# Product-key top-k of a decoder layer: the first part of each block cut into one head and one head

## The chip, the cores and the metric

The kernel runs on one core of a Trainium2 chip. The metric is device time in microseconds (us) of one execution; the median of several runs is compared. A core has a matrix engine (PE, whose weight loads are listed as PEld), a vector engine (DVE), a scalar engine (ACT), GpSimd (POOL), a queue engine (SP) and 16 DMA engines that all of them share.

## The reference, cut to what matters

One layer: a mixer (sliding-window attention and gated DeltaNet) with a LayerNorm behind it, and then PEER, a feed-forward layer that picks single-neuron experts by product keys. For a block of 128 tokens:

```python
q = (xb @ w_query).reshape(L, PEER_HEADS, 2, PEER_QUERY_DIM // 2)          # 8 heads, two halves each
s = jnp.einsum('lhpd,hpkd->lhpk', q, sub_keys)                             # 128 scores per half
vals, idx = lax.top_k(s, K)                                                # K = 16
cand = (vals[..., 0, :, None] + vals[..., 1, None, :]).reshape(L, PEER_HEADS, K * K)
cidx = (idx[..., 0, :, None] * PEER_N_KEYS + idx[..., 1, None, :]).reshape(L, PEER_HEADS, K * K)
best, pos = lax.top_k(cand, K)
expert = jnp.take_along_axis(cidx, pos, axis=-1)
gate = jax.nn.softmax(best, axis=-1)
u, v = expert_u[expert], expert_v[expert]                                  # rows of 1024
h = jax.nn.gelu(jnp.einsum('ld,lhkd->lhk', xb, u), approximate=False)
return jnp.einsum('lhk,lhkd->ld', (h * gate).astype(xb.dtype), v)
```

There are 1024 tokens, 1024 channels and 16384 experts, all in float32. Each token fetches 8 heads x 16 experts = 128 rows of u and v, 8 KB each: 1.07 GB of the 1.24 GB that the kernel reads.

## The kernel before, in words

The tokens go in 8 blocks of 128. For each block n the program runs `mix(n)`: convolution and attention, DeltaNet, output projection, first LayerNorm (its result is x1), queries, key scores and the top-k that gives the expert indices. Every engine has its own instruction stream, written out by hand for all blocks, and waits on semaphores of the others.

The experts' work is spread over this stream in *pairs*. A block has 128 slots (16 per head), and pair q is its slots 2q and 2q+1, 64 pairs in all. For a slot:

- POOL issues an indirect gather of 1 MB (128 tokens' rows of u and v) into one of ten places of a ring in SBUF (`RING = 10`, L538). The gather of slot j waits until slot j - 10 is added up (`added`), and the first gather of each *part* of slots until DVE has written the part's indices (`staged`).
- DVE takes the dot product of x1 with the row of u (L1809), a custom instruction of 1.22 us.
- ACT makes gelu(h) times the gate and a diagonal matrix of it (L1301 to L1308).
- PE adds the rows of v, weighted, into two PSUM banks (L988; the 8 rows of a pair in the trace). It signals `added`.

Where pairs are worked off is a table. `mark("name")` stands at named places of each engine's stream; `EARLIER` says how many pairs of the block *before* are done at each mark, `OWN` how many of the block's own, at the marks from `top1` on. The own pairs come first in a block's count: pairs 0 to 14 are done at OWN's marks while the block's own top-k is still going on, pairs 15 to 63 at EARLIER's marks in the next block's `mix`. PE stays one pair behind at each mark, so that it doesn't wait for ACT. In EARLIER the last pairs stand so: `shift1` 55, `x1_T` 56, `half_q` 57, `qu0` 58, `top0` 59, `more0` 60, `sel0` 61, `rest0` 62, `pick0` 63.

The first of these marks stand behind the first LayerNorm. Then PE transposes x1 (L623) and makes the queries in eight chunks (`channels_out`, L611), each one head wide, its weights streamed by SP through two chunk buffers (chunks 2 and 5 are kept in SBUF). After two chunks ACT copies the queries (L1255), PE multiplies them with the keys of two heads (four lists of 128 scores, L948), and ACT copies the scores (L1259). DVE's top-k takes *four parts of two heads* (`for i in range(4)`). Each finds the 16 best of its four lists (`sixteen_best`, twice eight: MAX8, FIND_INDEX8, MATCH_REPLACE8), makes 256 candidates per head, finds the 16 best of these, looks up their indices, and writes `expert_used` for 32 slots (L1789), which signals `staged`. The marks `top`, `more`, `sel`, `rest` and `pick` with the part's number stand inside.

After the first part comes the change of blocks, `turn_over`: DVE normalises the gates of heads 0 and 1 (`weights_out`, which needs ACT's exponents), waits for the last add of the block before, reads the sums (L1827), copies the first 32 gates and x1 (L1798), and goes on with part 1, where its first own pair stands. PE's stream then goes on with input projections of the next blocks (`pass_steps`, weights streamed too): six chunks of weights in even blocks, five in odd ones, none in the last.

In block 0 there are no earlier pairs; the ring still holds weights there, and its gathers also wait until PE has used the chunk in their place (`early_place`: the second to seventh place hold streamed query chunks).

Of the kernel before, what the change touches and what calls it, by code (L numbers as in the profile page):

```python
# [28 lines left out]
P = 128  # L29
# [22 lines left out]
PAIRS = SLOTS // 2  # L52
SPAN = P // 2
# [67 lines left out]
def constants():  # L121
# [28 lines left out]
    scale1=1, shift1=1, x1_T=1, half_q=1, qu0=1, top0=1, more0=1, sel0=1, rest0=1, pick0=1,  # L150
# [41 lines left out]
def build(nc, io):  # L192
    ctx = ExitStack()
    with ctx:
# [169 lines left out]
        queries_c = signal("queries_c", 4)  # L364
        key_scores = signal("key_scores", 4)
        key_scores_c = signal("key_scores_c", 4, before=1)
# [13 lines left out]
        staged = signal("staged", 4)  # L380
        stored = signal("stored", 16, before=32)
        DVE_STEPS, ACT_STEPS, LN_STEPS = 94, 6, 7
# [171 lines left out]
        def _(pe):  # L554
# [129 lines left out]
            def pass_steps(n):  # L684

                def step(kind, c, m, b, t):
                    if t < 3 and KINDS[kind][0] == c:
                        if t == 0:
                            pe.wait_ge(xT_in[m % 2], 16 * (n + 1 if m % 2 else m // 2 + 1))
                        elif m == n + 1:  # L690
                            pe.wait_ge(*out_ready.at(n, 0))
                            pe.wait_ge(*key_scores_c.at(n, 4))
# [116 lines left out]
            def mix(n, mark, turn_over, early=False):  # L809
# [123 lines left out]
                def query_chunks(i):  # L933
                    if i >= 2:
                        pe.wait_ge(*queries_c.at(n, i - 1))
                    for c in (2 * i, 2 * i + 1):
                        if c == 1:
                            mark("half_q")
                        b = bank[i % 2]
                        channels_out(n, IN_CHUNKS + OUT_CHUNKS + c, [b[:, (2 * (c % 2) + j) * P:(2 * (c % 2) + j + 1) * P] for j in range(2)], oTv)  # L940

                def score_keys(i):
# [3 lines left out]
                    for j in range(4):  # L946
                        l = 4 * i + j
                        mm = pe.matmul(bank[2][:, j * P:(j + 1) * P], arena[:, (A_QP + i % 2) * 512 + j * P:(A_QP + i % 2) * 512 + (j + 1) * P],  # L948
                                       sk[:, l, :], start=True, stop=True)
# [46 lines left out]
            def second_norm_rows(n):  # L996

                pe.wait_ge(*key_scores_c.at(n, 4))
# [22 lines left out]
        def _(act):  # L1021
# [178 lines left out]
            def mix(n, mark):  # L1200
# [52 lines left out]
                def queries_out(i):  # L1253
                    act.wait_ge(*used(IN_CHUNKS + OUT_CHUNKS + 2 * i + 1, n))
                    act.copy(tile(A_QP + i % 2), bank[i % 2][:, :]).then_inc(queries_c.sem, 1)  # L1255

                def key_scores_out(i):
                    act.wait_ge(*key_scores.at(n, i + 1))
                    act.copy(tile(A_S + i), bank[2][:, :]).then_inc(key_scores_c.sem, 1)  # L1259
# [5 lines left out]
                mark("half_q")  # L1265
# [78 lines left out]
        def _(dve):  # L1344
# [282 lines left out]
            def mix(n, mark, turn_over):  # L1627
# [102 lines left out]
                mark("half_q")  # L1730
                mark("qu0")
                for i in range(4):
                    dve.wait_ge(*key_scores_c.at(n, i + 1))
                    then(n, sixteen_best(n, best_v, best_i, [arena[:, A_S * 512 + l * KEYS:A_S * 512 + (l + 1) * KEYS] for l in range(4 * i, 4 * i + 4)], 0,
                                         lambda: mark(f"top{i}")))
                    dve.tensor_copy(best_if[:, :], best_i[:, :])
                    mark(f"more{i}")
# [176 lines left out]
```

## Time and profile before

| | |
|---|---|
| median of 3 runs | 3132.76 us (3129.85 to 3139.18) |
| the profiled execution: its span | 3125.8 us |
| around the span (median less span) | 7 us; the profiled execution has no time of its own beside its span |
| PE, DVE, ACT, POOL busy | 76%, 72%, 37%, 38% of the span |
| read from HBM | 1229.21 MB, 395 GB/s over the span |
| gathers | 1024 of 1 MB, 15.3 us from issue to landing (median) |

Busy time is a share of the whole span and tells little here, since the stretches of a block differ; the windows and the timelines below cut it by stretch. A row of a timeline gives start, duration, engine, line, what is written and read, the count of instructions merged, and in brackets how long the engine had stood idle and what ended that.

### The profile page before, as it was taken

What the parts mean: (1) busy time and instruction counts of PE and PEld (TensorE: products, weight loads), DVE (VectorE), ACT (ScalarE), POOL (GpSimd) and SP (SyncE); (2) the same over time, 40 slices, a digit from 0 to 9 for tenths busy, and PEclk for the clock granted to TensorE, in tenths of its full rate; (3) what the DMA queues carried; (4) which work ended last, traced back from release to release, by engine and by line L of the source; (5) the groups of instructions that cost most, each with busy time, mean ns of one, the idle gap of its engine ahead of it and who ended that gap; (6) DMA issues with size and microseconds to landing.
All of it is one profiled execution on the core that took longest, in us unless ns stands there. A gap on an engine that the chain in (4) does not pass through costs nothing.

```text
span 3125.8 us, 37857 instructions
## 1 busy us (share of the span) xinstructions
PE 2377.5 (76%) x11858; PEld 1336.4 (43%) x11858; DVE 2235.4 (72%) x5625; ACT 1142.6 (37%) x3500; POOL 1186.3 (38%) x1028
## 2 busy tenths in 40 slices
PE   8897778868789777887778678886778677775554
PEld 7684435424356343543346343553435334341111
DVE  5387666986579766797668965698657976588544
ACT  4123533344323533335333453325433263322222
POOL 0033442344423444234532444224442335424442
PEclk9998999879899898988989898888988889877777
DMA  8189999999999999999999999999999999989997
GB/s 347 41 335 414 420 419 406 396 418 420 420 405 417 417 420 420 396 405 418 421 419 403 418 420 420 389 390 421 420 420 394 418 419 420 420 352 367 422 421 307
DMA packets 189000, 1235.90 MB, mean 395 GB/s; under 512 B 21752, under 2 KB 21880, under 8 KB 54656
## 3 DMA queue, kind: packets, MB, share of 16 engines
q0 software_dynamic: 147456, 1073.81, 83.3%
q1 hardware_dynamic: 39168, 154.32, 12.5%
q10 hardware_dynamic: 2176, 5.36, 0.4%
q8 instruction: 95, 1.56, 0.2%
q14 instruction: 105, 0.86, 0.1%
HBM read 1229.21 MB, written 4.19 MB: 395 GB/s over the span
## 4 chain that ended last, share of the span: by engine, by line
PE 35%; DVE 31%; DMA 18%; ACT 8%; issue 6%; POOL 2%; DVEq 0%; POOLq 0%; SPq 0%; ACTq 0%
DMA ring<-in_uv,expert_used 17%; PE expert_sum L988 14%; DVE ring L1809 13%; PE bank L611 9%; PE bank L592 2%; ACT diag L1308 2%; PE bank L600 2%; PE bank L618 2%; POOL ring L538 2%; DVE arena L1448 2%; DVE conv L1468 1%; DMA chunk<-in_weights 1%; DVE arena L1463 1%; DVE arena L1457 1%; DVE arena L1455 1%
## 5 line engine op out<-in xcount | busy, mean ns | idle before, releaser
L538 POOL DMA_INDIRECT ring<-in_uv,expert_used x1024 | 1186.1, 1158 | 1903.2 <-PE expert_sum L988 1410.5
L988 PE MATMUL expert_sum<-ring,diag 128*64 128x512 f32 x4096 | 1189.4, 709 | 645.7 <-ACT diag L1308 644.6
L1809 DVE CUSTOM_DVE_ANT_0 ring<-ring,x_pair 128x1024 f32<-128x1024 f32 x1024 | 1224.7, 1222 | 430.8 <-DMA ring<-in_uv,expert_used 426.1
L988 PEld LDWEIGHTS expert_sum<-ring,diag 128*64 128x64 f32 x4096 | 308.6, 154 | 1273.1 <-issue 1258.0
L1301 ACT ACTIVATE h_raw<-h_raw 128x2 f32<-128x2 f32 x512 | 104.2, 204 | 1390.2 <-DVE h_raw L1809 1389.6
L1308 ACT ACTIVATE diag<-const,h_raw 128x64 f32<-128x64 f32 x1024 | 292.7, 332 | 0.5 <-PE expert_sum L988 0.5
L1304 ACT ACTIVATE h_raw<-h_raw,gate_used 128x1 f32<-128x1 f32 x1024 | 245.6, 286 | 16.7
L611 PEld LDWEIGHTS bank<-oT,chunk 128*128 128x128 f32 x1344 | 152.7, 192 | 22.7 <-issue 22.7
L611 PE MATMUL bank<-oT,chunk 128*128 128x128 f32 x1344 | 158.6, 277 | 0.0
L1448 DVE MAX8 arena<-arena 128x8 f32<-128x128 f32 (+1 forms) x384 | 103.7, 325 | 49.7 <-ACT arena L1259 44.5
L600 PE MATMUL bank<-chunk,oT 128*128 128x256 f32 x464 | 110.8, 390 | 0.0
L600 PEld LDWEIGHTS bank<-chunk,oT 128*128 128x128 f32 x464 | 86.2, 192 | 39.1 <-issue 28.4
L611 PEld LDWEIGHTS bank<-o_cat,chunk 128*128 128x128 f32 x768 | 90.7, 197 | 20.0 <-issue 19.0
L1255 ACT COPY arena<-bank 128x512 f32<-128x512 f32 x32 | 18.8, 586 | 211.6 <-PE bank L611 211.6
L611 PE MATMUL bank<-o_cat,chunk 128*128 128x128 f32 x768 | 95.2, 283 | 0.7 <-DMA chunk<-in_weights 0.7
L618 PEld LDWEIGHTS bank<-arena 128*128 128x128 f32 x640 | 76.8, 194 | 41.6 <-issue 38.1
L1301 ACT ACT_TABLE_LOAD x72 | 92.4, 1283 | 2.6 <-DVE h_raw L1809 1.4
L618 PE MATMUL bank<-arena 128*128 128x128 f32 x640 | 86.6, 285 | 2.0 <-ACT arena L1217 0.6
L1809 DVE DVE_READ_ACCUMULATOR2_ANT h_raw<- 128x1 f32 x1024 | 83.1, 81 | 0.0
L592 PE MATMUL bank<-chunk,o_cat 128*128 128x256 f32 x320 | 76.4, 392 | 5.0 <-DMA chunk<-in_weights 4.9
L1468 DVE SCALAR_TENSOR_TENSOR conv<-conv_in,conv_w,conv 128x128 f32<-128x128 f32 x288 | 77.7, 341 | 0.0
L592 PE MATMUL bank<-chunk,xT_even 128*128 128x256 f32 x272 | 70.9, 419 | 7.6 <-DMA chunk<-in_weights 7.6
(275 smaller groups left out, 2686.6 us busy)
## 6 DMA issues: line engine op xcount, KB each, us to landing
chunk<-in_weights SPq DMA_DIRECT2D x228, 512.0 KB, 8.3
ring<-in_weights SPq DMA_DIRECT2D x17, 1024.0 KB, 23.2
ring<-in_uv,expert_used POOLq DMA_INDIRECT x1024, 15.3
chunk<-in_weights SPq DMA_DIRECT2D x4, 1024.0 KB, 20.2
x<-in_x SPq DMA_DIRECT2D x8, 512.0 KB, 14.1
out<-oT ACTq DMA_DIRECT2D x8, 512.0 KB, 9.0
o_cat<-in_xT SPq DMA_DIRECT2D x7, 512.0 KB, 13.8
xT_even<-in_xT SPq DMA_DIRECT2D x4, 512.0 KB, 9.3
```

The costliest lines, as they stand in the source:

```text
L538: pool.indirect_dma_start(out=place(n, j), out_offset=None, in_=io["uv"], in_offset=bass.IndirectOffsetOnAxis(ap=expert_used[:, j:j + 1], ...
L592: mm = pe.matmul(out, act[:, k, :], w[:, k % 4, :], start=(k == 0), stop=(k == KT - 1))
L600: mm = pe.matmul(out, act[:, k, :], w[:, k % 4, :], start=(k == ks[0]), stop=(k == ks[-1]))
L611: mm = pe.matmul(out, w[:, k % 4, i * P:(i + 1) * P], act[:, k, :], start=(k == 0), stop=(k == KT - 1))
L618: mm = pe.matmul(out[:, hs], lhsT[:, hs], rhs[:, hs], start=True, stop=True)
L988: mm = pe.matmul(expert_sum[i][c * SPAN:(c + 1) * SPAN, :], diag[:, (j % DIAGS) * SPAN:(j % DIAGS + 1) * SPAN], place(n, j)[:, D + i * 512 ...
L1301: act.activation(h_raw[:, pair[0]:pair[1] + 1], h_raw[:, pair[0]:pair[1] + 1], ACT.Gelu).then_inc(gelued.sem, 1)
L1304: act.activation(h_raw[:, j:j + 1], h_raw[:, j:j + 1], ACT.Copy, scale=gate_used[:, j:j + 1]).then_inc(weighted.sem, 1)
L1308: act.activation(diag[:, (j % DIAGS) * SPAN:(j % DIAGS + 1) * SPAN], C["halves"], ACT.Copy, scale=h_raw[:, j:j + 1]).then_inc(diag_ready.s ...
L1448: ins = dve.max(values[:, one[part]], one[2])
L1468: stt(out=convo[:, t, :], in0=conv3[n % 2][:, t, k:k + P], scalar=conv_w[:, t * TAPS + k:t * TAPS + k + 1], in1=convo[:, t, :], op0=ALU.mu ...
L1809: dve.tensor_tensor_reduce(u, u, x_pair[:, (j % 2) * D:(j % 2 + 1) * D], 1.0, 0.0, ALU.mult, ALU.add, h_raw[:, j:j + 1]).then_inc(dotted.s ...
```

## The change

The top-k now has five parts. `PICKS` gives the first list and the number of lists of each: one head, one head, then three times two heads. Query copies, key scores, score copies and `staged` follow these parts. The marks of the first two parts are called 0 and H, and the turn of the blocks stands behind part H, that is behind the first two heads as before. The pairs at these marks are set anew.

```diff
+PICKS = ((0, 2), (2, 2), (4, 4), (8, 4), (12, 4))
+PICK_MARKS = ("0", "H", "1", "2", "3")
...
-    scale1=1, shift1=1, x1_T=1, half_q=1, qu0=1, top0=1, more0=1, sel0=1, rest0=1, pick0=1,
+    scale1=1, shift1=1, x1_T=0, qu0=1, top0=0, sel0=1, pick0=1, topH=2, selH=2, pickH=1,
...
 # POOL
-                    if j % PART == 0:
-                        pool.wait_ge(*staged.at(n, 1 + j // PART))
-                        alone(pool)
+                    for i, (l, _) in enumerate(PICKS):
+                        if j == l * TOPK // 2:
+                            pool.wait_ge(*staged.at(n, i + 1))
+                            alone(pool)
...
 # PE
-                query_chunks(0)
+                query_chunk(0)
                 score_keys(0)
                 mark("qu0")
-                query_chunks(1)
+                query_chunk(1)
                 mark("top0")
+                query_chunk(2)
                 score_keys(1)
-                mark("more0")
-                query_chunks(2)
                 mark("sel0")
+                query_chunk(3)
+                query_chunk(4)
+                mark("pick0")
                 score_keys(2)
-                mark("rest0")
-                query_chunks(3)
-                mark("pick0")
+                query_chunk(5)
+                mark("topH")
+                query_chunk(6)
                 score_keys(3)
+                mark("selH")
+                query_chunk(7)
+                mark("pickH")
+                score_keys(4)
                 turn_over(n)
...
 # ACT
-                mark("more0")
+                mark("sel0")
                 queries_out(2)
-                mark("sel0")
+                mark("pick0")
                 key_scores_out(2)
-                mark("rest0")
+                queries_out(3)
+                mark("topH")
+                key_scores_out(3)
+                mark("selH")
                 exponents(1, slice(0, PART))
-                queries_out(3)
-                mark("pick0")
-                key_scores_out(3)
+                queries_out(4)
+                mark("pickH")
+                key_scores_out(4)
...
 # DVE
-                for i in range(4):
+                for i, (l, k) in enumerate(PICKS):
...
-                    by_pair(expert_used[:, i * PART:(i + 1) * PART], pos_hi).then_inc(staged.sem, 1)
-                    mark(f"pick{i}")
-                    if i == 0:
+                    by_pair(expert_used[:, slots], pos_hi[:, 0:wide]).then_inc(staged.sem, 1)
+                    mark(f"pick{name}")
+                    if i == 1:
                         weights_out(n, 1, slice(0, 2))
                         turn_over(n)
```

The pairs now stand: `shift1` 55, `qu0` 56, `sel0` 57, `pick0` 58 (behind the first `staged`), `topH` 59 and 60, `selH` 61 and 62, `pickH` 63.

On PE, from the transposes of x1 on (L623 before, L626 after), where L611 and L614 are query chunks (16 matmuls make one), L948 and L949 key scores, and L988 and L995 adds (4 make a pair). Before:

```order
L623 MATMUL bank<-const,x 128x128 x8
L988 MATMUL expert_sum<-ring,diag 64x512 x4
L611 MATMUL bank<-oT,chunk 128x128 x16
L988 MATMUL expert_sum<-ring,diag 64x512 x4
L611 MATMUL bank<-oT,chunk 128x128 x16
L948 MATMUL bank<-sub_keys,arena 128x128 x4
L988 MATMUL expert_sum<-ring,diag 64x512 x4
L611 MATMUL bank<-oT,kept 128x128 x16
L611 MATMUL bank<-oT,chunk 128x128 x16
L988 MATMUL expert_sum<-ring,diag 64x512 x4
```

And after the change, in the same place:

```order
L626 MATMUL bank<-const,x 128x128 x8
L614 MATMUL bank<-oT,chunk 128x128 x16
L949 MATMUL bank<-sub_keys,arena 128x128 x2
L995 MATMUL expert_sum<-ring,diag 64x512 x4
L614 MATMUL bank<-oT,chunk 128x128 x16
L614 MATMUL bank<-oT,kept 128x128 x16
L949 MATMUL bank<-sub_keys,arena 128x128 x2
L995 MATMUL expert_sum<-ring,diag 64x512 x4
L614 MATMUL bank<-oT,chunk 128x128 x32
L995 MATMUL expert_sum<-ring,diag 64x512 x4
```

The first key scores moved ahead of pair 55's add and behind one chunk instead of two; by the end of the fifth chunk three pairs are added, where it was five.

On DVE, around the writing of the first indices (CAST to `expert_used`), where L1809 and L1824 are dot products (an entry with `ring` each, two make a pair) and L1827 and L1842 read the sums of the block before. Before:

```order
L1765 SCALAR_TENSOR_TENSOR arena<-arena 128x32
L1789 CAST expert_used<-arena 64x16 x4
L1809 ISA ring,h_raw<-ring,x_pair 128x1024
L1809 ISA h_raw 128x1
L1809 ISA ring,h_raw<-ring,x_pair 128x1024
L1809 ISA h_raw 128x1
L1778 TENSOR_REDUCE small<-gate 128x2
L1779 RECIPROCAL small<-small 128x2
L1780 TENSOR_TENSOR gate<-gate,small 128x32
L1827 SCALAR_TENSOR_TENSOR oT<-x_pair,expert_sum 64x512 x4
```

And after the change, the first head's indices and what follows them:

```order
L1780 SCALAR_TENSOR_TENSOR arena<-arena 128x16
L1804 CAST expert_used<-arena 64x8 x4
L1824 ISA ring,h_raw<-ring,x_pair 128x1024
L1824 ISA h_raw 128x1
L1824 ISA ring,h_raw<-ring,x_pair 128x1024
L1824 ISA h_raw 128x1
L1459 MAX arena<-arena 128x8 x2
L1466 MAX_INDEX arena<-arena 128x8 x2
L1468 MATCH_REPLACE arena<-arena 128x128 x2
L1824 ISA ring,h_raw<-ring,x_pair 128x1024
...
```

Behind the first indices there was one pair, and the turn of the blocks; now there are six pairs (58 to 63) and the whole second head in between.

## Rows read from the trace of the kernel before

**Rows 1.** The page's first line.
```profile
span 3125.8 us, 37857 instructions
```

**Rows 2.** Windows (columns: Rows 3): own pairs 2, 3, 7; rest; lines 1302.3:1394.3.
```profile
932.70:1025.10 92.40, 73.76 (x464) 49.41 (x464) 88.13 (x282) 34.88 (x107) 30.56 (x28) 0.90 1.02 418
1302.30:1394.30 92.00, 72.14 (x304) 41.67 (x304) 88.12 (x282) 34.10 (x107) 31.25 (x28) 0.89 1.00 408
2782.10:2871.10 89.00, 46.94 (x122) 12.43 (x124) 85.22 (x273) 24.60 (x83) 29.66 (x28) 0.69 0.95 359
1394.30:1601.10 206.80, 157.69 (x696) 77.11 (x696) 138.71 (x272) 89.69 (x269) 96.99 (x80) 0.87 1.01 419
...
L1809 DVE CUSTOM_DVE_ANT_0 ring<-ring,x_pair 128x1024 f32<-128x1024 f32 x30 | 35.6, 1222 | 0.3
...
L538 POOL DMA_INDIRECT ring<-in_uv,expert_used x28 | 31.3, 1116 | 57.5 <-PE expert_sum L988 52.6 <-issue 4.9
```

**Rows 3.** Windows, turnovers: us, busy PE, PEld, DVE, ACT, POOL, PEclk, DMA, GB/s.
```profile
494.20:564.50 70.30, 59.22 (x384) 40.44 (x384) 50.63 (x149) 19.55 (x63) 20.92 (x21) 0.92 0.97 392
862.20:932.70 70.50, 63.28 (x416) 44.38 (x416) 50.39 (x148) 19.52 (x63) 21.57 (x21) 0.95 1.00 403
1232.30:1302.30 70.00, 58.82 (x384) 40.39 (x384) 50.60 (x150) 19.55 (x63) 21.43 (x21) 0.91 0.97 393
1601.10:1670.90 69.80, 64.17 (x416) 45.67 (x416) 50.52 (x148) 19.55 (x63) 21.65 (x21) 0.93 0.99 401
1970.40:2041.60 71.20, 60.94 (x384) 41.24 (x384) 50.49 (x149) 19.55 (x63) 21.59 (x21) 0.88 0.96 386
2342.10:2413.20 71.10, 60.83 (x384) 41.21 (x384) 50.48 (x148) 19.55 (x63) 21.53 (x21) 0.88 0.97 392
2711.10:2782.10 71.00, 60.91 (x384) 41.21 (x384) 50.45 (x149) 19.56 (x63) 21.58 (x21) 0.88 0.92 377
```

**Rows 4.** Timeline of PE, block 3's turnover: adds of pairs 55, 63, 0; chunk 0.
```profile
1240.35 1.94 PE L988 MATMUL expert_sum<-ring,diag 128*64 128x512 f32 x8
1242.22 3.84 PE L611 MATMUL bank<-oT,chunk 128*128 128x128 f32 x32
...
1290.34 1.94 PE L988 MATMUL expert_sum<-ring,diag 128*64 128x512 f32 x8 [0.32 <-ACT diag L1308]
...
1306.08 3.68 PE L988 MATMUL expert_sum<-ring,diag 128*64 128x512 f32 x8 [10.18 <-ACT diag L1308]
```

**Rows 5.** Timeline of POOL, the same turnover: gathers of pairs 61, 63, 0, 5.
```profile
1248.73 0.94 POOL L538 DMA_INDIRECT ring<-in_uv,expert_used  x1 [2.86 <-PE expert_sum L988]
...
1265.41 1.04 POOL L538 DMA_INDIRECT ring<-in_uv,expert_used  x1 [7.03 <-PE expert_sum L988]
...
1286.18 1.16 POOL L538 DMA_INDIRECT ring<-in_uv,expert_used  x1 [18.50 <-DVE expert_used L1789]
...
1310.54 1.08 POOL L538 DMA_INDIRECT ring<-in_uv,expert_used  x1 [11.40 <-PE expert_sum L988]
```

**Rows 6.** Timeline of DVE, the same turnover: indices of part 0, own dot 0.
```profile
1284.56 0.72 DVE L1789 CAST expert_used<-arena 64x16 uint32<-64x16 f32 x4
...
1302.28 1.22 DVE L1809 CUSTOM_DVE_ANT_0 ring<-ring,x_pair 128x1024 f32<-128x1024 f32 x1
```

**Rows 7.** Timelines of PE, DVE and POOL, block 0's first part and first gathers.
```profile
140.70 7.41 PE L611 MATMUL bank<-oT,ring 128*128 128x128 f32 x64 [0.73 <-ACT oT L1250]
...
150.71 0.87 DVE L1448 MAX8 arena<-arena 128x8 f32<-128x128 f32 x4 [11.89 <-ACT arena L1259]
...
166.97 0.72 DVE L1789 CAST expert_used<-arena 64x16 uint32<-64x16 f32 x4
...
176.34 1.23 DVE L1809 CUSTOM_DVE_ANT_0 ring<-ring,x_pair 128x1024 f32<-128x1024 f32 x1
...
168.66 1.08 POOL L538 DMA_INDIRECT ring<-in_uv,expert_used  x1 [168.21 <-DVE expert_used L1789]
...
184.22 1.69 POOL L538 DMA_INDIRECT ring<-in_uv,expert_used  x1 [2.12 <-PE expert_sum L988]
```

More of the change, by code:

```diff
@@ L363, in build @@
         x1_Tc = signal("x1_Tc", 2)
-        queries_c = signal("queries_c", 4)
-        key_scores = signal("key_scores", 4)
-        key_scores_c = signal("key_scores_c", 4, before=1)
+        queries_c = signal("queries_c", len(PICKS))
+        key_scores = signal("key_scores", len(PICKS))
+        key_scores_c = signal("key_scores_c", len(PICKS), before=1)
         best_sub = signal("best_sub", 2)
@@ L931, in mix, with query_chunk @@
                 pe.wait_ge(*x1_Tc.at(n, 2))
-                def query_chunks(i):
-                    if i >= 2:
+                def query_chunk(c):
+                    i = [l // 2 <= c < (l + k) // 2 for l, k in PICKS].index(True)
+                    at = 2 * c - PICKS[i][0]
+                    if i >= 2 and at == 0:
                         pe.wait_ge(*queries_c.at(n, i - 1))
[L936 to L940, printed above, removed]
+                    channels_out(n, IN_CHUNKS + OUT_CHUNKS + c, [bank[i % 2][:, (at + j) * P:(at + j + 1) * P] for j in range(2)], oTv)
                 def score_keys(i):
@@ L1727, in mix @@
                 mark("x1_T")
-                mark("half_q")
                 mark("qu0")
-                for i in range(4):
+                for i, (l, k) in enumerate(PICKS):
+                    name, heads, wide = PICK_MARKS[i], k // 2, k // 2 * TOPK
+                    slots = slice(l // 2 * TOPK, l // 2 * TOPK + wide)
                     dve.wait_ge(*key_scores_c.at(n, i + 1))
[L1734 to L1737, printed above, removed]
-                    cands = [arena[:, A_CAND * 512 + h * 256:A_CAND * 512 + (h + 1) * 256] for h in range(2)]
+                    then(n, sixteen_best(n, best_v, best_i, [arena[:, A_S * 512 + m * KEYS:A_S * 512 + (m + 1) * KEYS] for m in range(l, l + k)], 0,
+                                         lambda: mark(f"top{name}")))
+                    dve.tensor_copy(best_if[:, 0:k * TOPK], best_i[:, 0:k * TOPK])
+                    if i > 1:
+                        mark(f"more{name}")
+                    cands = [arena[:, A_CAND * 512 + h * 256:A_CAND * 512 + (h + 1) * 256] for h in range(heads)]
                     for h, cd in enumerate(cands):
@@ L1742, in mix @@
                     then(n, ins)
[L1743 to L1745 removed]
+                    then(n, sixteen_best(n, top_v, top_p, cands, 0, lambda: mark(f"sel{name}")))
+                    ins = tt(gt[:, l // 2:l // 2 + heads], tv[:, 0:heads], tv[:, 0:heads, 0:1].to_broadcast([P, heads, TOPK]), ALU.subtract)
+                    if i in (1, 4):
                         ins.then_inc(best_sub.sem, 1)
[L1747 to L1754 removed]
+                    if i > 1:
+                        mark(f"rest{name}")
+                    ts(pos_u[:, 0:wide], top_p[:, 0:wide], 4, None, ALU.logical_shift_right)
+                    then(n, ts(pos_v[:, 0:wide], top_p[:, 0:wide], TOPK - 1, None, ALU.bitwise_and))
+                    dve.tensor_copy(pos_hi[:, 0:wide], pos_u[:, 0:wide])
+                    then(n, dve.tensor_copy(pos_lo[:, 0:wide], pos_v[:, 0:wide]))
+                    hot = [arena[:, at:at + heads * 256].rearrange("p (h k i) -> p h k i", h=heads, k=TOPK)
+                           for at in (A_S * 512 + l * KEYS, A_CAND * 512)]
+                    sides = [(side, h) for side in range(2) for h in range(heads)]
                     for side, h in sides:
```

37 lines of the change are left out of this document (14 added, 23 removed).

## The prediction

> **What bounds the kernel now.** First the page: a span of 3125.8 us on the one core [rows 1]; the median of the three runs is 3132.8, so 7 us lie around the span, and I take my sum from the span and carry it to the median unchanged. Then the windows of busy time, cut at the places where the vector engine (DVE) changes its work. One block of tokens (about 369 us) has three stretches. In the *rest* (from the end of the block's own 15 pairs to the next first LayerNorm) the DMA queues move 419 GB/s [rows 2]; nothing in any window goes above 420, so there the kernel is bound by bytes. In the *turnover* (from the LayerNorm through the queries and the first top-k to the next block's first pair), 70 to 71 us long in all seven, they move 377 to 403 GB/s [rows 3]. In the *own pairs* (first to fifteenth pair of the new block, while the top-k of heads 2 to 7 goes on) they move 408 to 418, and 359 in the last block, which has no weights to fetch [rows 2].
>
> The reader should see what limits each. In the own pairs of block 3 the 30 dot products wait 0.3 us in all, while POOL waits 52.6 us for PE to free ring slots, and DVE is busy 88.1 of 92.0 us [rows 2]: compute sets the pace there, and the DMA keeps up just about. In the turnover PE runs almost without a gap from the transposes to the add of pair 63 (1240.35 to 1292.28), DVE is busy only 50.6 of 70.0 us [rows 3, 4]. There POOL stands 18.5 us, until DVE has written the new block's indices at 1285.28, and only then issues its gather 0, at 1286.18 [rows 5, 6]. That is the gap that the change goes for. Its size: at 420 GB/s the seven turnovers lose (420 minus the rate) / 420 of their length [rows 3], that is 4.7, 2.9, 4.5, 3.2, 5.8, 4.7 and 7.3, together **33 us**. It is all there is to win at them, and 1% of the span.
>
> **The change, part by part.**
>
> *Indices come earlier, in block 0.* Two heads of top-k now take from the first MAX8 at 150.71 to the index casts' end at 167.69, 17.0 us [rows 7]. Nothing runs between, so that is the pure price. The first head alone starts after one query chunk instead of two: PE's 64 matmuls of 7.41 us [rows 7] become 32 of 3.7, and copies and key scores get shorter by 0.9 us together; so at 146.1. Of the 17.0 us I count 13.7 in instructions that come once per list or per head (four lists of MAX8 take 0.87 us [rows 7]) and 3.3 in ones that stay: 6.85 + 3.3 = 10.1 us (bounds: 8.5, all of it halved, and 17.0). Indices at 156.2, gather 0 a microsecond later as now (168.66 after 167.69), at 157.2 instead of 168.66: **11.5 us earlier** (bounds 4.6 and 13).
>
> What is kept of that: the ring has ten slots of 1 MB, 2.5 us each at 420 GB/s. Slots 5 and 6 still hold the last two streamed query chunks, which PE has used near 169.5 and 174.3 (by the prices below), so the sixth and seventh gather come late: 1.2 us of idle queue. The tenth has landed at 186.5, and the eleventh needs pair 0 added. Now that gather starts at 184.22 [rows 7]; after the change the exponents of the first two heads wait on ACT behind the fourth key-score copy (those scores are done only at 170.3), so weights, row copies and dot 0 move from 176.34 [rows 7] to 179.0, and the gather to 187.2, flowing 1.5 us later: 2.2 us idle. The own pairs of block 0 then run 2.6 us later on PE. 11.5 - 1.2 - 2.2 - 2.6 = **5.5 us kept** (bounds: 0, and 11.5 if the lag is taken up by the weights, on which the end of that stretch depends).
>
> *Block 1 on: PE's new order.* I follow block 3's turnover with PE's prices [rows 4]: a query chunk 3.8 us (3.7 back to back), a pair's add 1.9, key scores 1.1 for four lists, 0.6 for two. From the transposes' end at 1240.4: wait for the copy of x1 0.7, chunk 0 3.8, wait for the copy of its queries 0.5, scores 0.6, pair 55: 1247.9. Chunks 1 and 2, scores, pair 56: 1257.8. Chunks 3 and 4, pair 57: 1267.1. Scores, chunk 5, pairs 58 and 59: 1275.6. Chunk 6, scores, pairs 60 and 61: 1284.3. Chunk 7, pair 62, scores, pair 63: **1293.1, against 1292.3 now** (1290.34 + 1.94). The work is the same; the two early waits that pair 55 used to cover cost the 0.8. DVE's dot 0 moves from 1302.28 [rows 6] to about 1303.2.
>
> *What the gathers do.* One goes out 0.8 us after the add that frees its slot (1310.54 after 1309.76 [rows 4, 5]). The indices are ready at 1259.1 (first MAX8 at 1246.6, when chunk 0's two lists are scored and copied; 10.1 us; pair 57's two dots of 1.2 between) instead of 1285.3 [rows 6], but gather 0 needs pair 59 added: so 1276.5 instead of 1286.18. Ten of the 26 us are used; the other sixteen are waste, because five pairs now stand behind. The price is paid in front: the gathers of pair 61 go from 1248.73 to 1258.6 and of pair 63 from 1265.41 to 1274.6 [rows 5], and between them the queue runs dry twice, for 1.5 and 2.7 us, in which weight loads fill in most. I leave **1.5 us lost per turnover** (bounds 0 and 4.2).
>
> *What is kept at the turnovers.* Won: 33 - 7 x 1.5 = 22 us of transfer. But it is won in front of the own pairs, which compute paces. Where those have no slack for the queue it is given back: it finds its ten slots full and waits. In blocks 1 and 3 (408 GB/s in block 3 [rows 2]) I keep 0.7 each, in blocks 5 and 7 (359 in block 7 [rows 2]) nothing, and the 1 us by which dot 0 is later is lost outright. In the even blocks (418 in block 2 [rows 2]: six weight chunks to stream, the queue hardly ever empty) I keep what is won: 1.4, 1.7 and 3.2. Sum 1.4 - 2.0 + 6.3 = **5.7 us** (bounds: -14, if dot 0 is 3 us late everywhere and two thirds of it count, and +22).
>
> *More instructions.* One part more per block: 13 short DVE instructions of about 0.18 us (four index casts take 0.72 [rows 7]) and their waits, 2.5 us, and two more ACT copies. They lie beside PE's chain, for which DVE has 19 us to spare in the turnover [rows 3]; without that cover 2.5 x 7 = 17 us. The Trainium skill (VectorE: DVE Perf Modes, "The TRN2 errata") speaks against such a split: vector operations pay a fixed latency per instruction, 58 cycles at 0.96 GHz, so many small ones pay it often. By it, as an estimate, 13 x 0.06 = 0.8 us per block; the rows, with the duration in them, say 2.5, and both are hidden.
>
> Sum: 5.5 + 5.7 = 11.2 us off: span 3114.6, median **3122** (3132.8 - 11.2), 0.36% faster. This measurement tells about 0.3% (9.4 us) from no change.
>
> **Rivals.**
>
> *The whole gap is kept.* If the own pairs take the early slots up (DVE's dots never waited there, so only their order in the queue would have to improve), 22 us at the turnovers and 8 to 11 in block 0 stay: 3101. For it: the rest is bound by bytes, so each byte moved earlier ends the block earlier. Against it: POOL's 52.6 us of waiting for PE in the own pairs. The Trainium skill (Perfetto Trace Analysis, "Optimization Strategy") asks to find the gaps of the most-contended engine and make what they wait for start sooner; by that rule alone this rival is the forecast. The trace agrees that the queue is the most contended, and differs in the two stretches where it waits for compute.
>
> *It changes nothing to speak of.* The queue's gap moves from before gather 0 to before gather 10 of each block, and block 0 keeps 2 us: 3131. For it: the own pairs' pace, and that PE's work is the same. Against it: the even blocks, with queues at 418 GB/s.
>
> *Slower.* Query chunk 4 is now wanted at 1261.5, some 6 us sooner than now, while its load can start only when chunk 1 has left its buffer (about 1251.6) and shares the queue with gathers. If PE waits for it, the adds of pairs 57 to 63 and dot 0 all move, and in compute-paced stretches that is time. The point from which it decides: 1.6 us of such waiting per turnover eat the gain; 2.9 us, 7 x 2.9 = 20.3, turn it into a loss of 9: 3142. For it: loads that share the queue get only part of it. Against it: the gathers themselves run dry at 1258, just then.
>
> **Chances.** Forecast 0.45, whole gap kept 0.20, nothing 0.23, slower 0.12. The forecast's own range is 3114 to 3129; a good half of it lies beyond 0.3%. So faster 0.45, same 0.43, slower 0.12. The range takes in both neighbours and the bounds of block 0: 3103 to 3138.
>
> **What would show it.** Gather 0 of block 0 near 157 and of block 3 some ten us before the last add; in the turnovers' windows 405 to 412 GB/s instead of 377 to 403; in the own pairs of odd blocks a lower rate than now; dot 0 within 2 us of its distance now from the transposes. The forecast is wrong if PE waits for weights inside the query chunks, if the turnovers grow beyond 72 us, or if the own pairs get shorter.

## The result and the profile after

The changed kernel takes **3140.67 us** (median of 20 runs, 3133.02 to 3143.98) where the kernel before takes 3131.98 (20 runs on the same chip, 3121.16 to 3141.07): a ratio of **1.0026, 95% interval [1.0017, 1.0034]**. It is slower by a quarter of a per cent, 8 to 9 us. The forecast was 3122, and the range ended at 3138. The profiled execution has a span of 3136.4 us, 10.6 more than [rows 1]. It took 3138.2 us in all, so only 1.8 us lie around a span. The 7 us of the table of the kernel before are therefore mostly the distance of its profiled execution from the median: that execution was shorter than most, and of the 10.6 us some 2 come from which executions were profiled.

Stage by stage. The windows of the seven turnovers after (columns as in [rows 3]):

```profile
491.70:564.00 72.30, 60.30 (x384) 41.28 (x384) 52.84 (x161) 19.81 (x65) 22.59 (x21) 0.90 1.00 408
861.40:935.30 73.90, 63.55 (x416) 44.54 (x416) 52.81 (x161) 19.74 (x65) 20.38 (x21) 0.95 1.02 414
1233.90:1306.40 72.50, 60.17 (x384) 40.66 (x384) 52.87 (x161) 19.71 (x65) 22.38 (x21) 0.91 1.01 410
1602.50:1676.50 74.00, 63.34 (x416) 44.32 (x416) 52.93 (x162) 19.80 (x65) 19.52 (x21) 0.95 1.02 413
1975.20:2049.30 74.10, 59.29 (x384) 40.58 (x384) 52.75 (x162) 19.73 (x65) 20.73 (x21) 0.91 1.00 404
2346.90:2419.40 72.50, 60.31 (x384) 40.69 (x384) 52.90 (x162) 19.82 (x65) 21.16 (x21) 0.90 1.01 415
2717.00:2793.40 76.40, 61.73 (x384) 42.69 (x384) 53.05 (x162) 19.81 (x65) 23.26 (x21) 0.88 0.99 399
```

The last column is what the change was to bring: 399 to 415 GB/s instead of 377 to 403. The first duration is what it cost: each turnover is 1.4 to 5.4 us longer than in [rows 3], 515.7 us in sum against 494.1 (from the starts of DVE's dots). Where do these 21.6 us come from? The timeline of PE in block 3's turnover, from the first query chunk to the add of pair 57 and then the add of pair 63, answers to [rows 4]:

```profile
1243.17 3.84 PE L614 MATMUL bank<-oT,chunk 128*128 128x128 f32 x32 [0.73 <-ACT oT L1257]
1247.47 0.71 PE L949 MATMUL bank<-sub_keys,arena 128*128 128x128 f32 x4 [0.46 <-ACT arena L1263]
1248.12 1.94 PE L995 MATMUL expert_sum<-ring,diag 128*64 128x512 f32 x8
1249.98 3.84 PE L614 MATMUL bank<-oT,chunk 128*128 128x128 f32 x32
...
1259.64 4.73 PE L614 MATMUL bank<-oT,chunk 128*128 128x128 f32 x40
1265.92 2.94 PE L614 MATMUL bank<-oT,chunk 128*128 128x128 f32 x24 [1.55 <-DMA chunk<-in_weights]
1268.79 1.94 PE L995 MATMUL expert_sum<-ring,diag 128*64 128x512 f32 x8
...
1294.71 1.94 PE L995 MATMUL expert_sum<-ring,diag 128*64 128x512 f32 x8 [0.32 <-ACT diag L1319]
```

Chunks 3 and 4 are 64 rows of matmuls (a matmul has two rows here; "x32" is one chunk). After 40 of them PE stands 1.55 us: the second half of chunk 4's weights has not landed. In the page's list of groups this wait did not exist before (first line below); now it is there once per turnover, 11.4 us in all, with 5.0 for the copy of x that no pair covers any more (second line below):

```profile
L611 PE MATMUL bank<-oT,chunk 128*128 128x128 f32 x1344 | 158.6, 277 | 0.0
```

```profile
L614 PE MATMUL bank<-oT,chunk 128*128 128x128 f32 x1344 | 162.6, 280 | 16.4 <-DMA chunk<-in_weights 11.4 <-ACT oT L1257 5.0
```

The chain of waits of the same stretch follows that half from its issue, right behind chunk 1's last matmul, to its landing (each row: start, duration, what):

```profile
1250.05 3.78 PE bank L614 x32
1253.91 11.96 DMA chunk<-in_weights
1265.92 2.94 PE bank L614 x24
```

Gather 0 of block 3 does come early. The first block of rows is POOL's (a gather of pair 63, gather 0, the first gather of pair 5), the second DVE's (the first head's indices, dot 0); [rows 5, 6] have them before:

```profile
1278.06 0.94 POOL L541 DMA_INDIRECT ring<-in_uv,expert_used  x1 [4.35 <-PE expert_sum L995]
...
1280.55 1.42 POOL L541 DMA_INDIRECT ring<-in_uv,expert_used  x1 [0.30 <-issue]
...
1314.39 1.35 POOL L541 DMA_INDIRECT ring<-in_uv,expert_used  x1 [14.78 <-PE expert_sum L995]
```

```profile
1260.75 0.87 DVE L1804 CAST expert_used<-arena 64x8 uint32<-64x8 f32 x4
...
1306.41 1.23 DVE L1824 CUSTOM_DVE_ANT_0 ring<-ring,x_pair 128x1024 f32<-128x1024 f32 x1
```

It no longer waits for the indices, which were ready 19 us ahead of it, but follows pair 63's gathers at once. Then the ring is full: the gather of pair 5 waits 14.78 us for pair 0's add, where it waited 11.40 [rows 5]. The own pairs of blocks 2, 3 and 7 and their groups of lines in block 3 (1306.4 to 1398.5) show the same, beside [rows 2]:

```profile
935.30:1027.50 92.20, 73.64 (x464) 49.51 (x464) 88.29 (x282) 34.90 (x107) 29.55 (x28) 0.90 1.00 401
1306.40:1398.50 92.10, 70.41 (x304) 41.20 (x304) 88.21 (x282) 34.15 (x107) 30.19 (x28) 0.89 1.00 399
2793.40:2882.40 89.00, 46.45 (x122) 12.14 (x124) 85.22 (x273) 24.66 (x83) 29.71 (x28) 0.69 0.87 329
...
L1824 DVE CUSTOM_DVE_ANT_0 ring<-ring,x_pair 128x1024 f32<-128x1024 f32 x30 | 35.5, 1222 | 0.3
...
L541 POOL DMA_INDIRECT ring<-in_uv,expert_used x28 | 30.2, 1078 | 63.7 <-PE expert_sum L995 59.0 <-issue 4.7
```

Their lengths are as before to a fifth of a us, and the rates lower in all of them: 401 for 418, 399 for 408, 329 for 359. What came early waits. From dot 0 to dot 29 pass 86.2 us in the fastest blocks of both kernels.

The balance of the two spans, from the starts of the dots: block 0 up to its dot 108 -2.5, turnovers +21.6, own pairs up to dot 29 -2.2, rests -7.1, the end +0.9: together +10.7.

### The profile page after: what moved, and what is told of

It is laid out like the page before. It is cut to its first block, busy times and chain, and to the rows that moved or that the text cites. A ratio compares the mean times of both kernels' runs of the same rounds, so it can differ in the third digit from the quotient of the medians.

```text
span 3136.4 us, 38065 instructions
## 1 busy us (share of the span) xinstructions
PE 2380.2 (76%) x11858; PEld 1334.0 (43%) x11858; DVE 2251.2 (72%) x5729; ACT 1144.3 (36%) x3516; POOL 1196.5 (38%) x1028
## 4 chain that ended last, share of the span: by engine, by line
DVE 33%; PE 31%; DMA 20%; ACT 7%; issue 7%; POOL 2%; another core or an unknown queue 0%; DVEq 0%; ACTq 0%; POOLq 0%; SPq 0%
DMA ring<-in_uv,expert_used 16%; DVE ring L1824 14%; PE expert_sum L995 13%; PE bank L614 8%; DMA chunk<-in_weights 3%; POOL ring L541 2%; PE bank L603 2%; ACT diag L1319 2%; DVE arena L1459 2%; PE bank L621 2%; DVE arena L1474 1%; DVE conv L1479 1%; DVE arena L1468 1%; DVE arena L1466 1%; PE bank L744 1%
## 5 line engine op out<-in xcount | busy, mean ns | idle before, releaser
L995 PE MATMUL expert_sum<-ring,diag 128*64 128x512 f32 x4096 | 1195.2, 712 | 640.3 <-ACT diag L1319 636.0
L1824 DVE CUSTOM_DVE_ANT_0 ring<-ring,x_pair 128x1024 f32<-128x1024 f32 x1024 | 1220.0, 1223 | 366.1 <-DMA ring<-in_uv,expert_used 358.9
L995 PEld LDWEIGHTS expert_sum<-ring,diag 128*64 128x64 f32 x4096 | 309.9, 155 | 1284.0 <-issue 1269.1
L1315 ACT ACTIVATE h_raw<-h_raw,gate_used 128x1 f32<-128x1 f32 x1024 | 245.6, 286 | 16.7
L614 PE MATMUL bank<-oT,chunk 128*128 128x128 f32 x1344 | 162.6, 280 | 16.4 <-DMA chunk<-in_weights 11.4
L614 PEld LDWEIGHTS bank<-oT,chunk 128*128 128x128 f32 x1344 | 154.6, 193 | 42.4 <-issue 22.7
L614 PEld LDWEIGHTS bank<-o_cat,chunk 128*128 128x128 f32 x768 | 88.8, 194 | 19.2 <-issue 18.9
L614 PE MATMUL bank<-o_cat,chunk 128*128 128x128 f32 x768 | 93.2, 280 | 0.0
L1824 DVE DVE_READ_ACCUMULATOR2_ANT h_raw<- 128x1 f32 x1024 | 84.8, 83 | 0.0
L1263 ACT COPY arena<-bank 128x512 f32<-128x512 f32 (+1 forms) x40 | 20.0, 500 | 149.3 <-PE bank L614 149.3
L614 PEld LDWEIGHTS bank<-xT_even,chunk 128*128 128x128 f32 x576 | 67.9, 197 | 15.3 <-issue 15.3
```

The costliest lines, as they stand in the source:

```text
L614: mm = pe.matmul(out, w[:, k % 4, i * P:(i + 1) * P], act[:, k, :], start=(k == 0), stop=(k == KT - 1))
L995: mm = pe.matmul(expert_sum[i][c * SPAN:(c + 1) * SPAN, :], diag[:, (j % DIAGS) * SPAN:(j % DIAGS + 1) * SPAN], place(n, j)[:, D + i * 512 ...
L1315: act.activation(h_raw[:, j:j + 1], h_raw[:, j:j + 1], ACT.Copy, scale=gate_used[:, j:j + 1]).then_inc(weighted.sem, 1)
L1824: dve.tensor_tensor_reduce(u, u, x_pair[:, (j % 2) * D:(j % 2 + 1) * D], 1.0, 0.0, ALU.mult, ALU.add, h_raw[:, j:j + 1]).then_inc(dotted.s ...
```

## The experiments

Three theories stood against each other. **A**: compute paces the turnover and the own pairs, so a us that PE waits in the turnover is time, and a gap closed in the queue is worth next to nothing. **B**: the queue's bytes and gaps decide. **C**: the pairs now added late, with a thin queue in front of them, cost the time, not the weights. (Each ratio below compares a kernel's runs with runs of the kernel before on the same chip. Turnovers, waits and spans come from the one profiled execution of each kernel, which can lie up to 5 us off its median where that is not said otherwise.)

### e1: more work for PE in the turnover

```
...
+                        if c == 5 and n:
+                            again(c, [b[:, (2 * (c % 2) + j) * P:(2 * (c % 2) + j + 1) * P] for j in range(2)], oTv)
```

On top of the kernel before, in blocks 1 to 7: the 32 matmul rows of the kept chunk 5 run once more into the same bank, 25.9 us of PE in all by the forecast.

> The kernel before, with the sixth query chunk (a kept one, no load) multiplied twice in blocks 1 to 7: 32 more matmul rows, 3.7 us more of PE in each of the seven turnovers, 25.9 us in all, and nothing else. Theory A, that compute paces the turnover and the own pairs: dot 0 comes 3.7 us later and most of it is time, +15 to +26 us. Theory B, that the queue's bytes decide and PE only has to keep the ring moving: the queue catches up in its gaps, under +8 us.

Measured: 3156.48 us, ratio 1.0092 [1.0075, 1.0109], 28 us more than the kernel before beside it: a little above A's range and far above B's. The turnovers come to 530.5 us, 36 more. PE's rows between the transposes and the last add show 26 us more work, and 10 us more of waits for ACT's copies and diagonals that this work brought along; the rests give 8.7 back. That the loss comes out so near to 25.9 is therefore luck in part, but work added to PE's chain does lengthen the turnover by at least its own length: PE's chain is the pace there.

### e2: the gap closed without the change

```
-                    if j % PART == 0:
+                    if j % PART == 0 and (n == 0 or j):
...
+                table = expert_first if n and j < PART else expert_used
```

In blocks 1 to 7 the first 32 slots gather by block 0's first 32 indices, which are there from the start: other data, the same bytes, and no wait before gather 0. PE's order is that of before.

> The kernel before, but in blocks 1 to 7 the gathers of the first 32 slots take block 0's first 32 indices (a copy of them, so that part of the gathered rows is other data), and POOL no longer waits for DVE before gather 0. The gap in the queue at the turnovers is gone, with the old order of pairs, chunks and top-k. Theory A: the bytes that it wins are given back in the own pairs, since DVE and PE start them no sooner; 5 to 12 us faster. Theory B: the gap is what the turnovers cost; 20 to 33 us faster.

Measured: 3129.42 us, ratio **1.0004 [0.9991, 1.0017]**. The windows of the turnover and the own pairs of block 3:

```profile
1236.50:1306.20 69.70, 58.84 (x384) 40.38 (x384) 50.35 (x148) 19.56 (x63) 23.58 (x21) 0.92 1.02 417
1306.20:1398.30 92.10, 71.97 (x304) 41.80 (x304) 88.18 (x283) 34.13 (x107) 31.58 (x28) 0.89 0.99 391
```

The turnover runs at 417 GB/s instead of 393 and is as long as before; the own pairs fall from 408 to 391 and are as long as before. B falls. Even the few us that A left to the gap are not there.

### e3, e4, e7, e8: the waits of PE taken away, four ways

All four change numbers of the tables only. e3: kept chunks 2 and 4 instead of 2 and 5 (chunk 4 needs no load then):

```
-KEPT = (IN_CHUNKS + OUT_CHUNKS + 2, IN_CHUNKS + OUT_CHUNKS + 5)
+KEPT = (IN_CHUNKS + OUT_CHUNKS + 2, IN_CHUNKS + OUT_CHUNKS + 4)
```

> The changed kernel with query chunk 4 kept in SBUF in place of chunk 5 (the same space and the same bytes loaded), so that PE needs no load for the chunk it waited for. Theory A with the waits for weights as the main cause of the longer turnover (11.4 us in all in the profile of the changed kernel): 8 to 11 us faster than the changed kernel, near the kernel before. Theory C, that the later adds of pairs 55 to 59 (a thin queue in front) are the cause and the wait for weights is only where it shows: under 4 us faster than the changed kernel.

Measured: 3129.93 us, ratio 1.0007 [0.9997, 1.0017]. Set against the changed kernel's 1.0026 that is some 6 us faster: more than C allowed, and less than A's 8.

e4: pairs put in front, two less behind:

```
-    x1_T=0, qu0=1, top0=0, sel0=1, pick0=1, topH=2, selH=2, pickH=1,
+    x1_T=1, qu0=1, top0=1, sel0=1, pick0=1, topH=1, selH=1, pickH=1,
```

> The changed kernel with the pairs moved back to the front: 56 at x1_T, 57 at qu0, 58 at top0, 59 at sel0, 60 at pick0, 61 at topH, 62 at selH, 63 at pickH. PE adds pair 55 while x1 is copied, and the gathers of pairs 60 to 63 go out earlier, but the first head's indices come two pairs later. Theory C: turnovers shrink to 71 us and the time falls 8 us or more below the changed kernel's. Theory A with the weights as main cause: only the uncovered wait of 0.7 us per turnover comes back, 3 to 7 us, since chunk 4 is asked for a pair's add later at most.

Measured: 3128.62 us, ratio 1.0002 [0.9992, 1.0012], 7 to 8 us below the changed kernel. This lies between A's 7 and C's 8 and tells neither from the other. A's reason missed as well, since the waits for weights did go, to 1.6 us.

One of these two pairs alone, behind the transposes (e7, `x1_T=1, topH=1`):

> The changed kernel with one of the two topH pairs put behind the transposes of x, and nothing else. Theory A: it covers the copy of x (0.7 us in each of 7 turnovers, 5 us), and leaves the wait for chunk 4's weights (0.6 to 2.5 us, 11.5 in sum): turnovers 509 to 512 us in sum instead of 515.7, ratio to the kernel before 1.0008 to 1.0018. Theory C (adds of the front pairs that come too late are the cause, the weights are not): most of the loss gone, ratio 1.000 to 1.0005.

Measured: 3138.52 us, ratio 1.0031 [1.0019, 1.0043]. And the other alone, behind chunk 1 (e8, `top0=1, selH=1`):

> The changed kernel with one of the two selH pairs put behind query chunk 1, and nothing else. Theory A: chunk 4 is wanted 1.9 us later while its load starts as before, so 8 to 11 of the 11.5 us of waiting for weights go, and the 5 us for the copy of x stay: turnovers 503 to 508 us in sum, ratio to the kernel before 1.0000 to 1.0010. Theory C: the same loss as with one pair behind the transposes, so ratios of these two kernels within 0.0005 of each other.

Measured: 3131.67 us, ratio 1.0010 [1.0001, 1.0020].

So one pair behind chunk 1 takes most of the loss away, and one pair two places earlier, behind the transposes, none of it. C falls with that, since it put the two within 0.0005 of each other. A's number for e7 was wrong too (509 to 512 us of turnovers; 520.5 measured). The pair there covers the copy of x, but chunk 1's end, which starts chunk 4's load, and chunk 4's use move back together. From the issue of chunk 4's second half to its first use PE has 16.7 us of work in the kernel before, 10.5 in the changed kernel, 10.5 in e7 as well, and 12.4 to 12.5 in e8 and e4. The half itself lands 11.1 to 12.9 us after its issue in the changed kernel and 12.7 to 13.0 in e7; why it takes longer in e7 no row names. The group of the streamed chunks' matmuls in three kernels (e4, then the pair at x1_T, then at top0):

```profile
L614 PE MATMUL bank<-oT,chunk 128*128 128x128 f32 x1344 | 161.5, 278 | 1.8 <-DMA chunk<-in_weights 1.6
```

```profile
L614 PE MATMUL bank<-oT,chunk 128*128 128x128 f32 x1344 | 172.6, 290 | 16.5 <-DMA chunk<-in_weights 16.5
```

```profile
L614 PE MATMUL bank<-oT,chunk 128*128 128x128 f32 x1344 | 159.8, 278 | 5.3 <-ACT oT L1257 4.8 <-DMA chunk<-in_weights 0.5
```

### e5 and e6: both repairs, and a control

The kept chunks of e3 and the pairs of e4 together:

> The changed kernel with both repairs: query chunks 2 and 4 kept, and pairs also behind the x copy and behind query chunk 1. Theory A (the turnover is paced by TensorE's chain, whose waits for weights and for the x copy each count once): either repair already took these waits away, the turnovers stand at 493 us in sum with the pairs in front and can't fall below that, so the ratio to the kernel before is 0.9995 to 1.0005, as with the pairs in front alone. Rival C (kept chunk and place of the pairs are two separate causes, each worth some 7 us): both together are 7 us faster than either, ratio 0.9975 to 0.998.

Measured: 3131.10 us, ratio 1.0009 [0.9999, 1.0019], and turnovers of 510.1 us, not 493. The ratio's interval still reaches into A's range, but both theories missed: A by the turnovers, C by the time. PE's timeline in block 3 shows a new wait, at chunk 7:

```profile
1269.03 3.74 PE L614 MATMUL bank<-oT,chunk 128*128 128x128 f32 x32
...
1281.09 1.16 PE L614 MATMUL bank<-oT,chunk 128*128 128x128 f32 x8
1283.55 2.94 PE L614 MATMUL bank<-oT,chunk 128*128 128x128 f32 x24 [1.30 <-DMA chunk<-in_weights]
```

Chunk 7 takes the buffer of chunk 5, which ends at 1272.77; only 8.3 us of work lie between them, because the two pairs that e4 moved to the front stood there. The rule is the same, its place another.

The kept chunks 2 and 4 in the kernel before:

> The kernel before with query chunks 2 and 4 kept instead of 2 and 5, a control. Theory A: TensorE waits for no weights inside the query chunks of the kernel before, so there is nothing to take away: ratio 0.9992 to 1.0008. Rival D (the other choice of kept chunk is worth its 8 us by itself, and says nothing of the change): ratio 0.997 to 0.998.

Measured: 3138.58 us, ratio 1.0032 [1.0022, 1.0043]: slower, which neither theory expected. Here too the second half of chunk 7 comes late, but the waits are only 0.4 to 0.7 us in four turnovers (2.2 in sum). Most of the turnovers' 18.6 us lies behind the last add: from its end to dot 0 pass 83.8 us in the seven, where it was 69.6. The reading of the sums starts there 1.9 to 2.9 us after PE's last add ends in its rows, where it started 0.15 after, and ACT's copy of the last scores is late in the same way: PE's signals come later than its rows end. What holds them the rows don't name. So e3 by itself does not prove the weights; e7, e8 and e5 do, since there the wait and the turnovers move together.

### e9: the early gathers taken back

```
-                            pool.wait_ge(*staged.at(n, i + 1))
+                            pool.wait_ge(*staged.at(n, max(i + 1, 2)))
```

on top of the pairs in front. The text below says "in every block", but the edit reaches blocks 1 to 7 alone: the wait before block 0's gather 0 stands outside this loop (L546, `staged.at(0, 1)`), and that gather goes out as early as before, in the row shown behind the text.

> The version with the pairs in front, whose GpSimd waits for the second pick before gather 0, in every block: the early gathers are taken back, the rest stays. Theory A (early gathers are worth something in block 0 alone; the turnovers are paced by TensorE): block 0 reaches its dot of index 108 some 4 to 7 us later than 487.1, the turnovers stay at 490 to 496 us in sum, the own pairs move more bytes but take as long: ratio to the kernel before 1.001 to 1.0025. Rival B (each closed gap is kept in the pairs that follow): 15 us or more above the version with the pairs in front, ratio 1.005 or more.

```profile
157.25 1.07 POOL L541 DMA_INDIRECT ring<-in_uv,expert_used  x1 [156.80 <-DVE expert_used L1804]
```

Measured: 3134.83 us, ratio 1.0005 [0.9991, 1.0019]; the version with the early gathers had 1.0002. In six of the blocks 1 to 7 gather 0 now goes out 7 to 10 us ahead of the end of the last add, where it had 21 to 22. B's 15 us did not come; A's 1.001 to 1.0025 overlaps with the interval, but most of it rested on block 0, of which this run says nothing. Block 0 reaches its dot 108 at 489.7 instead of 487.1, and that is the spread between two executions of one program. The turnovers came to 505.3 us instead of 493.1, more than A allowed: three of the seven were long (76.4, 72.9 and 73.3), by late scores and late sums, the others 70.3 to 71.4.

### e10 and e11: the own pairs relieved

```
-OWN = {name: 1 for name in ("top1",) + NEXT_IN + AFTER_IN}
+OWN = {name: 1 + (name == "top3") for name in ("top1",) + NEXT_IN + AFTER_IN}
-    kv0=2
+    kv0=1
```

on top of the pairs in front, and on top of the kernel before.

> The version with the pairs in front, whose block's own top-k steps are spread over 16 pairs instead of 15 (one more pair behind top3, one less behind kv0). Theory A (the own pairs are paced by VectorE, 86.2 us from dot 0 to dot 29 in every kernel, so the bytes that came early wait in the ring): the 31st and 32nd index cost VectorE 2.6 us in this stage instead of some 5.4 us of transfers behind it, 2 to 2.7 us per block: 14 to 20 us faster, ratio to the kernel before 0.994 to 0.9965. Rival E (the own pairs are paced by the transfers, or the pair taken from kv0 costs as much): ratio 0.999 to 1.001.

> The kernel before with the same 16 pairs. Theory A in full (the gap of the queue at the turnover leaves the own pairs of the kernel before with transfers to catch up, at 408 to 418 GB/s, so both bounds lie together there): less than half of the gain of the changed kernel with 16 pairs, 0 to 7 us, ratio 0.998 to 1.000. Rival F (VectorE alone paces these pairs, the gap plays no part even then): the same gain as with the change, ratio 0.994 to 0.9965.

Measured: 3128.22 us, ratio 0.9987 [0.9970, 1.0004], and 3132.56 us, ratio 0.9994 [0.9985, 1.0004]. In the first, the stretch from dot 0 to dot 31 takes 640.9 us in blocks 1 to 7 instead of 658.6: the 2.5 us per block that VectorE's pace promised are there. The stretch behind it, up to dot 108, takes 1434.5 instead of 1416.3 and gives all of it back: counted from dot 0, dot 39 is already 2.4 us late, in the mean of blocks 1 to 6. So A's 14 to 20 us did not come, and Rival E's range is the one that the interval reaches. The second run lies in A's range and outside Rival F's, but without a gain in the first it separates little. (The profiled execution of the second was the longest of its 12, so its stages are not read.) Neither differs from the kernel before by more than the measurement tells.

## Why the prediction was wrong

For each kernel, in its one profiled execution: PE's waits between the transposes and the last add of the seven turnovers, for weights and of every kind; the sum of these seven stretches; the sum of the turnovers; the span. (The executions of e7 and e4 lie off their medians most: 5.0 us above and 4.6 below.)

| | weights | all waits | transposes to last add | turnovers | span |
|---|---|---|---|---|---|
| before | 0 | 7.0 | 373.7 | 494.1 | 3125.8 |
| changed | 11.4 | 26.2 | 395.7 | 515.7 | 3136.4 |
| other chunk kept (e3) | 0 | 14.5 | 380.7 | 500.9 | 3124.7 |
| pairs in front (e4) | 1.6 | 7.3 | 374.4 | 493.1 | 3122.2 |
| both (e5) | 13.5 | 19.2 | 391.0 | 510.1 | 3128.4 |
| a pair at x1_T (e7) | 16.5 | 24.9 | 401.0 | 520.5 | 3141.8 |
| a pair at top0 (e8) | 0.5 | 10.7 | 379.5 | 498.9 | 3130.3 |

**The step that failed** is PE's new order in block 1 and after: "Chunks 3 and 4, pair 57: 1267.1 ... The work is the same; the two early waits that pair 55 used to cover cost the 0.8." The prices of the work were right: without the 1.55 us of waiting, block 3's chain is within a tenth of the one that was written out (52.7 us from the transposes' end, and 54.2 measured). But the chain took chunk 4's weights as there. The rival *slower* named just this wait, with its place and its price, and got 0.12; it came true, with waits of 0.65 to 2.48 us per turnover in place of its 2.9.

That the rival's 3142 lies so near to the 3140.67 is luck in part: the waits come to 1.6 us in the mean, which by its own sum would only eat the gain, and the rest of the loss came because the gain itself was not there. Nor are the waits for weights all of it. PE's chain is 22.0 us longer in the seven turnovers. Of these, 11.4 are these waits and 5.0 those for the copy of x. Another 4.0 are longer waits for ACT's diagonals before the last add (6.2 us instead of 2.2), which no theory had: in five of the seven turnovers ACT's copy of the last queries starts 0.9 us after chunk 7 ends in PE's rows, where it started at once. What holds it is not shown.

The trace of before had a price that spoke for this rival. Its answer on transfers for 1250.5 to 1252.5, in which chunk 4's two halves are issued (size, and us from issue to landing, which the trace has for the first half alone):

```profile
chunk<-in_weights SPq DMA_DIRECT2D x2, 512.0 KB, 11.0
```

The rival itself said that the load starts at about 1251.6 and is wanted at 1261.5: 9.9 us for something whose first half took 11.0. "For it: loads that share the queue get only part of it" was left without that number, and "the gathers themselves run dry at 1258, just then" was an argument that no row measured. Measured after, for the second half: 11.96 us.

**The gap's worth** (5.7 us kept at the turnovers; at most 3 by the interval of e2) was a second, smaller error in the same direction. The gap closed as forecast: gather 0 of block 3 came 16 us ahead of the end of the last add, where it had come 6 ahead, the rates came within 399 to 415, and own pairs of odd blocks ran at lower rates. But even blocks kept nothing either: block 2's own pairs fell from 418 to 401 and stayed as long. The run without the index wait says the same of the whole gap, at 1.0004. The reason is the one that the prediction gave for the odd blocks alone: ten slots hold ten gathers, and the pairs that empty them are paced by VectorE. That "the queue hardly ever empty" at 418 GB/s marked a bound was the misreading: it was the queue catching up behind a turnover, with time to spare.

**Block 0** was built right, and its size is not refuted. The rows of its gathers 0 and 10 ([rows 7] before):

```profile
158.66 1.07 POOL L541 DMA_INDIRECT ring<-in_uv,expert_used  x1 [158.21 <-DVE expert_used L1804]
...
187.76 0.94 POOL L541 DMA_INDIRECT ring<-in_uv,expert_used  x1 [7.45 <-PE expert_sum L995]
```

Gather 0 was put at 157.2, gather 10 at 187.2, dot 0 at 179.0 (178.3 measured). Kept at dot 108 by this pair of executions: 2.5 us, not 5.5. But up to there the changed kernel, e4, e7, e8 and e9 run the same program, and they reach dot 108 at 491.7, 487.1, 491.7, 488.2 and 489.7, 489.7 in the mean; the kernel before and e1 reach it at 494.2 and 493.1. By these some 4 us are kept, with a spread between executions that is larger than the miss. No run takes block 0's early gathers back.

**The added instructions** cost what was said, 2.2 to 2.3 us of DVE per turnover ([rows 3] and the windows above), and are hidden.

**What of the loss the rests gave back.** 21.6 us of longer turnovers became 10.6 in the span: 7.1 came back in the rests, which are bound by bytes (8.7 in the run with PE's added work), 2.2 in the own pairs, and 2.5 are block 0's gain. That the rests get shorter because the queue moves on while PE waits was argued, not tried. The Trainium skill (Perfetto Trace Analysis, "Optimization Strategy") advises to find the gaps of the engine one optimizes for, within the stretch of interest, and to start sooner what they wait for; it adds that the most-contended engine can change from stretch to stretch. These runs agree with the second part: the queue's gap lies in a stretch that PE paces, and closing it gave 1.0004.

**What stays open.** Why the other kept chunks cost 0.3% in the kernel before, with so little waiting to be seen; why PE's signals come late there, in e9's three long turnovers and, by 0.9 us, in the changed kernel; and where the relieved own pairs' lead goes in the rest. No version here beats the kernel before by more than the measurement tells.

## What to carry to other kernels

When an edit draws work closer to a load, measure in the old trace both the time from that load's issue to its landing and the work that lies between the event that lets it be issued and its first use; if the second gets shorter than the first, the difference is the wait that the engine will show. Here the work fell from 16.7 to 10.5 us, against landings of 11.1 to 12.9. The old trace's 11.0 belongs to the first half of the weights; the wait was for the second. By e2, a gap in the busiest queue was worth nothing in front of a stage that another engine paces; look there for the engine with 0.3 us of idle time first. And of several places for a piece of covering work, the one between the buffer's last use and the load's first use helped (e8), while one ahead of both only moved both (e7).

## What the runs showed of the hardware

A wait for weights can cost more than itself. In the run with the pair at x1_T, PE waits 2.2 to 2.6 us for chunk 4's second half in each of the seven turnovers, and the 24 matmul rows behind it take 4.57 us; behind six of the seven waits of the changed kernel (0.65 to 2.48 us) they take 2.94. The windows around one of these waits (granted clock third from the end; 1.00 is the level of 2.4 GHz, and 0.62 a mean of that level and the one of 1.2 GHz):

```profile
1262.00:1266.70 4.70, 4.69 (x42) 4.50 (x40) 4.53 (x14) 0.71 (x2) 1.87 (x2) 1.00 1.02 417
1266.70:1268.90 2.20, 0.00 (x0) 0.00 (x0) 2.02 (x11) 1.03 (x5) 0.00 (x0) 1.00 1.02 421
1268.90:1273.40 4.50, 4.48 (x24) 4.33 (x24) 4.03 (x15) 0.00 (x0) 0.00 (x0) 0.62 1.01 413
```

Seven times 1.6 us are 11 us, as much as two thirds of the waits themselves, and with 24.9 - 7.0 = 17.9 us of waits they make the 27.3 us by which that kernel's chain is longer, to within 2. It is not a matter of the wait's length alone: in the changed kernel a wait of 2.48 us was followed by 24 rows in 2.94 us, and one of 2.46 us by the same in 4.33:

```profile
2007.90 2.94 PE L614 MATMUL bank<-oT,chunk 128*128 128x128 f32 x24 [2.48 <-DMA chunk<-in_weights]
...
2750.64 4.33 PE L614 MATMUL bank<-oT,chunk 128*128 128x128 f32 x24 [2.46 <-DMA chunk<-in_weights]
```

The Trainium skill (TensorE: Matmul & The Clock Gate, "HAM oscillation — how this bites in real kernels") describes matmuls that wait for a transfer and then start at the lower clock; the row at 1268.90 agrees, with 0.62, and so does the slow one at 2750.64 (granted clock 0.66), while the one at 2007.90 (1.00) shows that not every such wait does it.
